# Recurrence preparation of a two-layer mixer: key squares on ScalarE, the root read from PSUM, the spread inverse ahead of the gate products, and one modulation pair moved from the first layer's preparation to its loop

### Which function is being tuned?

```python
def _rwkv7_scan(r, w, k, v, z, b):
    def step(S, inp):
        r_t, w_t, k_t, v_t, z_t, b_t = inp
        s_z = jnp.einsum('ghvk,ghk->ghv', S, z_t)
        S = S * w_t[:, :, None, :] + s_z[..., None] * b_t[:, :, None, :] + v_t[..., None] * k_t[:, :, None, :]
        return S, jnp.einsum('ghvk,ghk->ghv', S, r_t)
    ...

def _bi_rwkv7(ul, uc, mu_prev, mu_next, w0, w2, a0, a2, g2, k_k, k_a, r_k, gn_g, gn_b, need_ctx_out):
    ...
    kk = heads(k * k_k)
    kk = kk * lax.rsqrt(jnp.sum(kk * kk, axis=-1, keepdims=True) + 1e-12)
    for d in range(2):
        ...
        log_w = -jax.nn.softplus(-(w0[d] + jnp.tanh(wd) @ w2[d])) - 0.5
        decay = jnp.exp(-jnp.exp(log_w))
        a = jax.nn.sigmoid(a0[d] + ad @ a2[d])
        g = jax.nn.sigmoid(gd) @ g2[d]
        kd = heads(k * (1.0 + (a - 1.0) * k_a))
        per_dir.append((heads(decay), kd, kk * heads(a), g))
    ...
    y = _rwkv7_scan(stack(rh, rh), stack(w_f, w_b), stack(k_f, k_b), stack(vh, vh),
                    stack(-kk, -kk), stack(b_f, b_b)).swapaxes(0, 1)
    ...

def first_block(...):
    for layer in range(DEPTH):
        sh1, sc1, g1, sh2, sc2, g2 = jnp.split((c_sil @ mod_w[layer] + mod_b[layer])[:, None, :], 6, axis=-1)
        ...
```

### What was edited?

- The squares of the keys (`sq`) are written by ScalarE, between the first and the second direction's decay sigmoids, instead of VectorE.
- The sums of squares go to bank 4 instead of bank 7; ScalarE reads the root's operand from there, so VectorE's copy of it into SBUF (`kkc`) falls away. TensorE's wait before the sums is now for the sigmoid `sw01`.
- On TensorE the spread of the inverse stands ahead of both gate products, and the second modulation pair, which stood between them, behind them.
- On ScalarE the copy of the first modulation pair moves into the first direction's decays, and the copy of the second one behind the second direction's decays.
- The first layer's preparation computes five modulation pairs instead of six; the loop's first pass computes two instead of one (a quarter at each of the places p1 to p8 of pass 0 instead of p1 to p4).
- Two waits of VectorE on all its own earlier work become waits on one named step.

```diff
--- before.py
+++ after.py
@@ -1450,19 +1450,19 @@
         lo_in = S("lora_loaded")
 
         pairs = [f"{hp}{d}" for d in range(2) for hp in range(2)]
-        an = [f"sw{x}" for x in pairs] + ["a00", "a10", "ka00", "ka10", "a01", "a11", "root"]
+        an = ["sw00", "sw10", "sq", "sw01", "sw11", "a00", "a10", "ka00", "ka10", "a01", "a11", "root"]
         an += [f"{x}{d}" for d in range(2) for x in ("ep", "pc", "en")] + ["ka01", "ka11", "g0", "g1"]
-        vn = ["kk0", "kk1", "sq", "scan00", "scan10", "kkc", "scan01", "scan11", "shift", "first"]
+        vn = ["kk0", "kk1", "scan00", "scan10", "scan01", "scan11", "shift", "first"]
         for d in range(2):
             vn += [f"kd{d}"] + ["inv"] * (not d) + [f"rk0{d}", f"rk1{d}"] + ["kkn0", "kkn1"] * (not d)
             vn += [f"{x}{hp}{d}" for x in ("z", "e", "r") for hp in range(2)] + [f"b1{d}", f"k{d}", f"b{d}"]
-        pn = ["w0", "w1", "kksum", "g0", "g1", "kkinv"]
+        pn = ["w0", "w1", "kksum", "kkinv", "g0", "g1"]
         A_, V_, P_ = Steps(S("rw_act"), an), Steps(S("rw_dve"), vn), Steps(S("rw_pe"), pn)
         W = lambda d, hp: bank(4 * d + hp)
         AB = lambda d, hp: bank((2, 3, 6, 0)[2 * d + hp])
         G = lambda d, hp: bank(2 * (1 - d) + hp)
         INV = lambda hp: bank(4 + hp)
-        square_sums = bank(7)[:, 496:512]
+        square_sums = bank(4)[:, 0:16]
 
         @block.tensor
         def _(pe):
@@ -1478,28 +1478,26 @@
                         pe.wait_ge(A_.h, A_.at("sw00"))
                     mm = pe.matmul(AB(d, hp), lora[64:128, d, c], us[64:128, 6 + 2 * d, :], start=True, stop=True)
                 mm.then_inc(P_.h, P_.one(f"w{d}"))
-            pe.wait_ge(V_.h, V_.at("sq"))
+            pe.wait_ge(A_.h, A_.at("sw01"))
             for i in range(8):
                 hp, b = divmod(i, 4)
                 mm = pe.matmul(square_sums[:, 2 * i:2 * i + 2], keys_of[0][:, hp, b * P:(b + 1) * P], head_cols, start=True, stop=True)
             mm.then_inc(P_.h, P_.one("kksum"))
-            pe.wait_ge(V_.h, V_.at("kkc"))
             fill(4)
-            for d in range(2):
-                pe.wait_ge(A_.h, A_.at(("a10", "a11")[d]))
-                for hp in range(2):
-                    mm = pe.matmul(G(d, hp)[:, 0:n], g2w[:, d, hp * P:(hp + 1) * P], us[:, 7 + 2 * d, c0:T], start=True, stop=True)
-                mm.then_inc(P_.h, P_.one(f"g{d}"))
-                if not d:
-                    fill(4)
             pe.wait_ge(V_.h, V_.at("inv"))
+            pe.wait_ge(A_.h, A_.at("sw11"))
             for i in range(8):
                 hp, b = divmod(i, 4)
                 for j, h in enumerate(hs):
                     mm = pe.matmul(INV(hp)[h, b * P:(b + 1) * P], over_head(kk_inv[:, 2 * i + j:2 * i + j + 1]), C("ident"),
                                    start=True, stop=True)
             mm.then_inc(P_.h, P_.one("kkinv"))
-            fill(4 * mod_here - 8)
+            for d in range(2):
+                pe.wait_ge(A_.h, A_.at(("a10", "a11")[d]))
+                for hp in range(2):
+                    mm = pe.matmul(G(d, hp)[:, 0:n], g2w[:, d, hp * P:(hp + 1) * P], us[:, 7 + 2 * d, c0:T], start=True, stop=True)
+                mm.then_inc(P_.h, P_.one(f"g{d}"))
+            fill(4 * mod_here - 4)
 
         @block.scalar
         def _(act):
@@ -1528,20 +1526,22 @@
                 edge = CH - 1 if d == 0 else 0
                 act.activation(pc[:, 2 * d:2 * d + 2, :], chunks_of(en[d])[:, :, :, edge], ACT.Exp, scale=rate)\
                     .then_inc(A_.h, A_.one(f"pc{d}"))
+                if not d:
+                    mod.copy(act, mod_done)
                 act.wait_ge(A_.h, A_.at(f"pc{d}"))
                 act.activation(en[d], en[d], ACT.Exp, scale=-rate).then_inc(A_.h, A_.one(f"en{d}"))
             decay_in(0)
+            act.wait_ge(V_.h, V_.at("kk1"))
+            act.activation(keys_of[0], kk, ACT.Square).then_inc(A_.h, A_.one("sq"))
             decay_in(1)
             rate_in(0)
             act.wait_ge(P_.h, P_.at("kksum"))
             key_scale(0)
-            mod.copy(act, mod_done)
             rate_in(1)
-            act.wait_ge(V_.h, V_.at("kkc"))
-            act.activation(kk_root, kk_root, ACT.Sqrt, bias=eps(EPS_KK)).then_inc(A_.h, A_.one("root"))
+            act.activation(kk_root, square_sums, ACT.Sqrt, bias=eps(EPS_KK)).then_inc(A_.h, A_.one("root"))
             decays(0)
+            decays(1)
             mod.copy(act, mod_done + 1)
-            decays(1)
             mod.copy(act, mod_done + 2)
             act.wait_ge(P_.h, P_.at("g1"))
             key_scale(1)
@@ -1564,18 +1564,13 @@
 
             for hp in range(2):
                 dve.tensor_scalar(kk[:, hp, :], k[:, hp, :], Q1(l, "k_k", hp), None, ALU.mult).then_inc(V_.h, V_.one(f"kk{hp}"))
-            own()
-            mult(keys_of[0], kk, kk, "sq")
             for d in range(2):
                 for hp in range(2):
                     dve.wait_ge(A_.h, A_.at(f"sw{hp}{d}"))
                     o = en[d] if d == 0 else bt[:, 0:2, :]
                     dve.tensor_tensor_scan(o[:, hp, :], C("not_first"), ep[d][:, hp, :], 0.0, ALU.mult, ALU.add)\
                         .then_inc(V_.h, V_.one(f"scan{hp}{d}"))
-                if not d:
-                    dve.wait_ge(P_.h, P_.at("kksum"))
-                    dve.tensor_copy(kk_root, square_sums).then_inc(V_.h, V_.one("kkc"))
-            own()
+            dve.wait_ge(V_.h, V_.at("scan11"))
             run, back = chunks_of(bt[:, 0:2, :]), chunks_of(en[1])
             for hp in range(2):
                 ins = dve.tensor_tensor(back[:, hp, :, 1:CH], run[:, hp, :, CH - 1:CH].broadcast_to((P, NCH, CH - 1)),
@@ -1590,7 +1585,7 @@
                 if not d:
                     dve.wait_ge(A_.h, A_.at("root"))
                     dve.reciprocal(kk_inv, kk_root).then_inc(V_.h, V_.one("inv"))
-                own()
+                dve.wait_ge(V_.h, V_.at(f"kd{d}"))
                 for hp in range(2):
                     dve.scalar_tensor_tensor(bonus[d][:, hp, c0:T], r[:, hp, c0:T], Q1(l, "r_k", hp), kd[:, hp, c0:T],
                                              ALU.mult, ALU.mult).then_inc(V_.h, V_.one(f"rk{hp}{d}"))
@@ -3540,7 +3535,7 @@
         @block.sync
         def _(sp):
             load_parts(sp, mod.n - 2 * early)
-        return recurrence(l, us, 10 * T, taps, mod, early, 6 if l == 0 else 5)
+        return recurrence(l, us, 10 * T, taps, mod, early, 5 if l == 0 else 5)
 
 
     second_high = Arena(12288).take_split(3 * PART, 3)
```

### What did one profiled run look like?

The page is one execution under the profiler, slowest core; times in us unless marked ns, Lnnn a source line. Parts: engine busy times, 40 slices in busy tenths (PEclk is TensorE's granted clock), DMA queues, the critical chain, the costliest instruction groups (busy, mean ns, idle before and its releaser), DMA issues.

```text
span 2774.3 us, 50146 instructions
## 1 busy us (share of the span) xinstructions
PE 2580.1 (93%) x20966; PEld 2178.6 (79%) x20966; DVE 1911.7 (69%) x2321; ACT 1480.3 (53%) x1809; POOL 117.8 (4%) x82
## 2 busy tenths in 40 slices
PE   7998898999998988889999999888988899989999
PEld 5875776888777768778888887776776889988999
DVE  4456865322344667578988989999999667666766
ACT  4354243222343442357777767888887455444543
POOL 0200000000003000011000000100000000000000
PEclk9999999999999999989999999999999999999999
DMA  9425101322225240069999999999997435533453
GB/s 377 190 74 206 36 3 61 111 102 91 91 91 209 80 176 4 2 258 355 359 358 344 365 344 371 406 392 417 401 394 325 171 124 188 190 141 107 167 187 118
DMA packets 81948, 581.78 MB, mean 210 GB/s; under 512 B 9288, under 2 KB 11088, under 8 KB 11856
## 3 DMA queue, kind: packets, MB, share of 16 engines
q1 hardware_dynamic: 78480, 571.48, 53.6%
q10 hardware_dynamic: 3264, 7.33, 0.8%
HBM read 577.73 MB, written 1.05 MB: 209 GB/s over the span
## 4 chain that ended last, share of the span: by engine, by line
PE 73%; DVE 12%; DMA 6%; ACT 3%; issue 3%; PEld 1%; PEldq 0%; POOL 0%; SPq 0%; ACTq 0%; POOLq 0%; DVEq 0%
PE banks L2796 11%; PE banks L1262 9%; PE banks L3255 9%; PE banks L1042 9%; PE banks L2839 8%; DMA ring<-parts 6%; PE banks L1288 4%; PE banks L1076 4%; DVE ring_split L3047 3%; PE banks L1719 3%; PE banks L3619 2%; PE banks L2790 2%; PE banks L2282 1%; PEld banks L862 1%; DVE ring_split L314 1%
## 5 line engine op out<-in xcount | busy, mean ns | idle before, releaser
L3047 DVE TENSOR_TENSOR ring_split<-ring,arena_split 128x2048 fp32r<-128x2048 f32 x336 | 760.8, 2287 | 68.9 <-ACT arena_split L2935 67.3
L2935 ACT ACTIVATE arena_split<-ring 128x2048 fp32r<-128x2048 f32 x336 | 638.5, 1918 | 50.6 <-DMA ring<-parts 48.1
L314 DVE TENSOR_TENSOR ring_split<-ring,arena_split 128x2048 fp32r<-128x2048 f32 x139 | 321.3, 2312 | 310.4 <-ACT arena_split L308 310.4
L308 ACT ACTIVATE arena_split<-ring 128x2048 fp32r<-128x2048 f32 x141 | 268.8, 1908 | 87.3 <-PE banks L1262 74.0
L2839 PE MATMUL banks<-arena_split 128*128 128x512 f32 x672 | 244.3, 404 | 51.3 <-DVE arena_split L3085 49.2
L2839 PEld LDWEIGHTS banks<-arena_split 128*128 128x128 f32 x672 | 127.6, 190 | 102.6 <-DVE arena_split L3085 30.5
L1042 PE MATMUL banks<-mix_split,ring_split 128*128 128x256 f32 x704 | 199.1, 283 | 0.0
L1042 PE MATMUL banks<-h_split,arena_split 128*128 128x256 f32 x704 | 197.6, 281 | 0.0
L1042 PE MATMUL banks<-mix_split,arena_split 128*128 128x256 f32 x704 | 196.6, 279 | 0.2
L2790 PE MATMUL banks<-arena_split 128*128 128x512 f32 x448 | 179.5, 401 | 0.2 <-DVE ring_split L3047 0.2
L2839 PE MATMUL banks<-ring_split,arena_split 128*128 128x512 f32 x448 | 178.0, 397 | 0.0
(11 more groups left out here) (472 smaller groups left out, 5641.2 us busy)
## 6 DMA issues: line engine op xcount, KB each, us to landing
ring<-parts SPq DMA_DIRECT2D x539, 1024.0 KB, 5.0
arena<-bias ACTq DMA_DIRECT2D x2, 2048.0 KB, 9.0
x_buf<-xt SPq DMA_DIRECT2D x2, 1024.0 KB, 6.7
arena<-parts SPq DMA_DIRECT2D x2, 1024.0 KB, 17.3
constants<-con SPq DMA_DIRECT2D x1, 1824.0 KB, 16.1
out<-x_buf ACTq DMA_DIRECT2D x4, 256.0 KB, 2.2
arena<-lora ACTq DMA_DIRECT2D x2, 256.0 KB, 5.0
arena<-gate ACTq DMA_DIRECT2D x2, 256.0 KB, 5.4
```

Source lines behind the costliest of these rows:

```text
L308: act.activation(high[:, m % depth, :], slots[:, n % RING, :], ACT.Copy).then_inc(w_high.h, w_high.one(times))
L314: dve.tensor_tensor(low_slots[:, n % RING, :], slots[:, n % RING, :], high[:, m % high.shape[1], :].bitcast(F32), ALU.subtract).then_inc(w ...
L2935: act.activation(high[:, m % RING, :], slots[:, m % RING, :], ACT.Copy).then_inc(wh_ok.h, 1)
L3047: dve.tensor_tensor(low_slots[:, m % RING, :], slots[:, m % RING, :], high[:, m % RING, :].bitcast(F32), ALU.subtract).then_inc(wl_ok.h, 1)
```

### What were the times without the change?

| | us |
|---|---|
| median of 3 runs | 2786.54 |
| lowest to highest | 2783.44 to 2787.59 |
| profiled execution, its own time | 2776.05 |
| span of the profile | 2774.3 |
| TensorE (PE) busy | 2580.1 (93%) |
| VectorE (DVE) busy | 1911.7 (69%) |
| ScalarE (ACT) busy | 1480.3 (53%) |

### What was expected?

The change acts in two recurrence preparations (some 36 and 30 us), each ending with VectorE's chain of products. Terms +1.3 - 0.7 + 1.1 gave 1.7 us more (0.06%): 2788 us predicted, range 2782 to 2793.

### Did it help?

The edit hardly moved the run time (+0.23%).

The changed kernel takes 2789.35 us (median of 13 runs, 2781.95 to 2793.52) and the kernel before, timed beside it, 2783.38 us (13 runs, 2769.44 to 2788.97). The ratio is 1.0023 with a 95% interval of 1.0013 to 1.0034: slower, by 6.4 us of 2783 (3.6 to 9.5). The profiled execution took 2788.19 us, with a span of 2786.4 us. The one profiled execution of before took 2776.05 us, 7 us under that median, with a mean granted clock of TensorE of 0.984 against 0.977 in the changed kernel's.

The account below looks back on a forecast made before the run.

Parts of the forecast that it names:

- The second layer's wait: Second layer's preparation: VectorE's second half waits for key scales ready at 1016.3 instead of beginning at 1014.97; stage ends about 1.3 us later.
- The first layer: First layer's preparation: the same wait cancels 3 us gained ahead; without the moved pair VectorE ends the stage near 268.0, saving 0.7 us.
- the gain ahead: First layer's preparation, before VectorE's wait for the second key scales: 3 us gained, which that wait was to cancel.
- The moved pair in the loop: Loop's first pass: four quarters of about 0.5 us each land in idle stretches; 1.1 us estimated to show.
- The sum of 1.7 us: Whole kernel: +1.3 - 0.7 + 1.1, or 1.7 us more, 0.06%.
- no change: Whole kernel: time within the bound of 0.2%, chance 0.87; faster 0.05, slower 0.08.
- The rival: ScalarE's square needs its own function table: two 1.28 us loads per layer, about 2793.5 us; chance of slower 0.08.

### Why the prediction named the wait and put its cost too low

The main cause of the measured 1.0023 (1.0013 to 1.0034; 6.4 us) is VectorE's wait for the second key scales: 3.8 us in the first layer's preparation and 1.9 us in the second's, none in the kernel before. ScalarE writes these scales, in program order, behind the copies of the second and third modulation pairs; the change put the spread, both gate products and the second pair on TensorE in front of that third pair. With the key scales alone moved ahead of those two copies the wait vanished and the changed kernel took 1.0002 of before (0.9990 to 1.0013). With the key scales moved back in the kernel before, so that VectorE waited 6.6 us, that kernel took 1.0048 (1.0032 to 1.0064). Moved forward in the kernel before, where nobody waits for them, they changed nothing (0.9996; 0.9985 to 1.0006). The moved pair is not the cause: with it put back into the first layer's preparation the changed kernel took 1.0026 (1.0014 to 1.0038). Nor is the slow start of the first layer's loop: with TensorE kept busy ahead of it, the kernel took 1.0028 (1.0014 to 1.0041).

Point by point:

1. **The second layer's wait, forecast as 1.3 us.** The wait came, with 1.87 us. (The forecast's own terms, 1004.9 + 2.0 + 2.1 + two pairs at 3.0, add up to 1015.0 and not to its 1014.8, so it should have said 1.5.) That the stage ends later for it is not shown. VectorE's second half begins 23.4 us into the stage against 21.8 in the profile of before, but in that profile the first modulation pair took 1.93 us, and in the changed kernel's 3.64, at a granted clock of 0.50. In the kernel before with its key scales moved forward, where VectorE does not wait for them, the pair took 3.46 us, and the second half began at 1025.85 - 1002.42 = 23.4 us as well (timeline of that kernel):

```profile
1002.42 0.88 DVE L1566 TENSOR_SCALAR arena<-arena,par 128x512 f32<-128x512 f32 x2 [1.26 <-POOLq L241]
...
1009.01 3.46 PE L532 MATMUL banks<-ring,condition_buf 128*32 128x256 f32 x32
...
1025.85 1.22 DVE L1563 TENSOR_TENSOR arena<-arena 128x1024 f32<-128x1024 f32 x1
```

   What the wait costs in the new order shows beside the changed kernel with its key scales moved ahead, where the pair took 3.64 us too: there the second half began 21.45 us into the stage, 2.0 us sooner.

2. **The first layer, where the wait was to cancel the gain ahead and 0.7 us were to be saved.** The direction of each part was right, the size of the wait was not. The second half was to begin 0.6 us later (its products ending at 268.0 instead of 267.4); it began 262.68 - 235.03 = 27.65 us into the stage against 26.17, or 1.5 us later, and the stage grew by 0.3 us (36.95 against 36.63) instead of shrinking. The spread and the gate products took longer than before: in the new order TensorE has no work for 2.32 us ahead of the spread, and the granted clock fell; in the profile of the changed kernel (start and end of a stretch, its us, busy time of PE, PEld, DVE, ACT and POOL, granted clock, DMA share, GB/s):

```profile
246.00:248.00 2.00, 0.06 (x4) 0.00 (x0) 0.79 (x1) 1.97 (x3) 0.00 (x0) 1.00 0.49 82
248.00:250.00 2.00, 1.62 (x23) 1.62 (x25) 1.49 (x3) 1.97 (x3) 0.00 (x0) 0.81 0.95 401
250.00:252.00 2.00, 2.00 (x13) 1.38 (x12) 0.68 (x2) 2.00 (x5) 0.00 (x0) 0.50 1.02 430
```

   Behind a stretch with TensorE busy for 0.06 of 2 us the granted clock is 0.81 in the mean of the next one and then 0.50, the lower of its two levels (1.2 GHz): the spread took 2.90 us instead of 1.97, and the gate products 4.40 instead of twice 1.98. All of it stands in the chain to the key scales. The Trainium skill, page "TensorE: Matmul & The Clock Gate", section "Part 1: The HAM clock gate (the "warmup" mystery)", has the array at 1.2 GHz when idle and 2.4 GHz when busy. By that rule this trace agrees, with the 0.50 coming behind the idle stretch, when TensorE was already busy again for the whole of 2 us.

3. **The moved pair in the loop, forecast as 1.1 us.** Right within what can be measured: the kernel before with that pair moved alone took 1.0003 (0.9990 to 1.0017), or +0.8 us (-2.8 to 4.7). The quarters did find idle time: the solve product that had waited 0.79 us in the kernel before starts right behind one.

4. **The sum of 1.7 us, and "no change" as by far the likeliest case.** This is the step that failed. The measured 6.4 us (3.6 to 9.5) lie just above the 0.2% that was named as the bound, though 2789.35 us is inside the range of 2782 to 2793. The term that was mis-sized is the net cost of the wait: the forecast set the wait against the time gained ahead of it, and was left with +1.3 us in one layer and nothing in the other. The runs show the wait with its full price and no measurable gain against it. The changed kernel without the wait, which keeps all that was gained ahead, is not measurably faster than the kernel before (1.0002; 0.9990 to 1.0013, so that a gain of 2.8 us is not excluded); with the wait it is 0.21% or 5.8 us slower, close to the 5.6 us that VectorE waits. The time gained ahead is there in the preparations of single profiles, and in the first layer it was lost again behind it: without the wait that preparation took 33.84 us instead of 36.95, and the loop behind it 139.90 instead of 137.10.

5. **The rival: a function table for the square.** It did not come about. The square stands between the sigmoids with no table load (timeline of ScalarE, changed kernel):

```profile
238.96 1.26 ACT L1509 ACTIVATE arena<-banks,par 128x512 f32<-128x512 f32 x2 [2.56 <-PE banks L1479]
...
240.12 1.05 ACT L1535 ACTIVATE arena<-arena 128x1024 f32<-128x1024 f32 x1
241.06 1.26 ACT L1509 ACTIVATE arena<-banks,par 128x512 f32<-128x512 f32 x2
```

   The square (L1535) follows the first sigmoids at once and the second ones follow it. The Trainium skill, page "ScalarE: Activation LUTs", section "Table sets: the hidden batching unit", says that tables are loaded as sets of functions and not one by one. The trace agrees: the square has no load of its own among the sigmoids, and the next two loads, of 1.28 us each, stand ahead of the root and of the exponentials.

What stays open: why 6.6 us of the wait cost 13.4 us (8.9 to 17.8) in the old order, where 5.6 us cost 5.8 in the new one. TensorE's clock goes with the wait. The mean granted clock of the timed runs was 0.976 to 0.979 in the four kernels in which VectorE waits for the second key scales, and 0.980 in the kernel before and in the three others without that wait. In the second layer's loop, whose code is the same in all of them, the profiles show 0.93 to 0.94 with the wait and 0.96 to 1.00 without it; here are the changed kernel, the kernel before with its key scales moved back, the kernel before with them moved forward, and the changed kernel with them moved ahead (stretches as above):

```profile
1035.36:1158.33 122.97, 106.17 (x3325) 96.99 (x3325) 82.55 (x183) 39.02 (x81) 0.00 (x0) 0.93 0.04 16
1037.88:1161.93 124.05, 107.11 (x3324) 98.07 (x3325) 82.54 (x183) 39.02 (x80) 0.00 (x0) 0.94 0.02 4
1033.98:1156.54 122.56, 105.33 (x3325) 96.02 (x3325) 82.35 (x183) 39.04 (x80) 0.00 (x0) 0.96 0.02 6
1035.04:1155.25 120.21, 101.63 (x3325) 92.51 (x3325) 82.28 (x183) 39.02 (x81) 0.00 (x0) 1.00 0.06 24
```

No run set the clock of that loop by itself, so it is not shown that the excess comes this way; TensorE was kept busy ahead of the first layer's loop alone.

### What carries over to other kernels?

An engine's program order ties a late product to whatever stands in front of it, filler too. Before work is moved forward on one engine, follow each result that the next half of the bottleneck engine needs back to the filler it now queues behind, on every engine, and place that result ahead of the filler's copies. Do not set time gained ahead of a wait against the wait: here it did not show in the kernel's time. A square that filled a wait of VectorE was free there; moving it left the wait longer (2.5 to 3.8 us).

### What did the runs show of the hardware that was not expected?

The loop's first products at the lower clock looked like the cost and were not. After 4.78 us with nothing to do, TensorE took 4.02 us for a block of products that takes 2.08 at full clock, with a granted clock of 0.50 from 272 to 280 us; four useless products kept the clock at 1.00 and the block at 2.08, and the kernel still took 1.0028 of before (1.0014 to 1.0041). Nor did the slow stretch grow with the idle time: in the kernel before with the pair moved alone, TensorE had nothing to do for 8.40 us, and the block took 2.08.
